# Four of eight gate units between the steps of the SSM input stage

## The diff under test

Gate units 0 to 3 are computed in halves, one half in each of the eight steps of the SSM input stage, behind the step's two w_mod units and ahead of the product of the step before; units 4 to 7 stay behind the steps. The halves use banks 6 and 7 in place of 4 and 5, and the sums of w_mod move from banks 3, 6 and 7 to 2 and 3. Units 2, 3 and 4 are loaded, rounded and split among the w_mod units. The recurrence still starts when all eight steps are done.

```diff
--- before.py
+++ after.py
@@ -53,8 +53,8 @@
 PREP_SIN = 5
 PREP1 = 6
 MODS = [(0, 0), (0, 1), (0, 3), (0, 4), (0, 2), (0, 5), (1, 0), (1, 1), (1, 2), (1, 3), (1, 4), (1, 5)]
-MOD_SUM = (0, 1, 4, 5, 2, 3, 2, 3, 2, 3, 2, 3)
-MOD_COL = (2, 3, 6, 7, 6, 7, 6, 7, 6, 7, 6, 7)
+MOD_SUM = (0, 1, 4, 5, 2, 2, 2, 2, 2, 2, 2, 2)
+MOD_COL = (2, 3, 6, 7, 3, 3, 3, 3, 3, 3, 3, 3)
 MOD_ROW = (0, 1, 2, 2, 2, 3, 2, 3, 2, 3, 2, 3)
 KIND = {0: 0, 1: 1, 3: 2, 4: 3}
 PI_PARTS = (6.28125, 0.0019353071693331003, 1.0253131677018246e-11)
@@ -162,8 +162,9 @@
                 mods(8 + 4 * hf, 12 + 4 * hf)
             rows(("q", l, hf), w, 4 * hf, 4, 0, 512)
         for i in range(8):
-            if i == 2:
-                mods(16 * (l + 1), 16 * (l + 2))
+            if i in (2, 3, 4):
+                m0 = 16 * (l + 1)
+                mods(m0 + (0, 4, 10)[i - 2], m0 + (4, 10, 16)[i - 2])
             rows(("gate", l, i), w, 0, 8, 1280 + 256 * i, 256)
         rows(("glu", l), a["w_glu"][l], 0, 4, 0, 512)
         for nb in range(2):
@@ -589,22 +590,26 @@
                         ins = nc.tensor.transpose(bank(b)[:, j * P:(j + 1) * P], QS[:, t, j * P:(j + 1) * P], EYE)
                     banks.end(ins, ("qT", l, t))
 
+            def gate_half(l, i, f):
+
+                c0 = 0 if l == 0 else CTX
+                w = unit(("gate", l, i))
+                key = ("gate", l, i, f)
+                banks.begin(pe, key, 6 + f)
+                for k in range(KT):
+                    ins = mm3(bank(6 + f)[:, 0:N - c0], lambda x, q: w[q][:, k, f * P:(f + 1) * P],
+                              lambda x, q: HT[:, x, k, c0:N], k == 0, k == KT - 1)
+                if f == 0:
+                    banks.end(ins, key)
+                else:
+                    banks.end_unit(ins, key, U[("gate", l, i)])
+
             def gates(l):
-                c0 = 0 if l == 0 else CTX
-                for i in range(8):
-                    if i == 1:
+                for i in range(4, 8):
+                    if i == 5:
                         gate_rows(l)
-                    w = unit(("gate", l, i))
                     for f in range(2):
-                        key = ("gate", l, i, f)
-                        banks.begin(pe, key, 4 + f)
-                        for k in range(KT):
-                            ins = mm3(bank(4 + f)[:, 0:N - c0], lambda x, q: w[q][:, k, f * P:(f + 1) * P],
-                                      lambda x, q: HT[:, x, k, c0:N], k == 0, k == KT - 1)
-                        if f == 0:
-                            banks.end(ins, key)
-                        else:
-                            banks.end_unit(ins, key, U[("gate", l, i)])
+                        gate_half(l, i, f)
 
             def attention(l):
                 banks.released(pe, ("kT", l))
@@ -702,6 +707,7 @@
                             banks.end(ins, ("gt", l, q, r))
                         for m in range(2 * q, 2 * q + 2):
                             mod_unit(m0 + m)
+                        gate_half(l, q // 2, q % 2)
                     if q >= 1:
                         p = q - 1
                         for r in range(2):
@@ -1141,6 +1147,18 @@
                     banks.wait(act, ("uc", l, q))
                     banks.release(nc.scalar.activation(UC[:, 8 * q:8 * q + 8, :].rearrange("p a b -> p (a b)"),
                                                        banks_t[6 + q % 2][:, :], ACT.Copy), ("uc", l, q))
+                def gate_out(i, f):
+                    banks.wait(act, ("gate", l, i, f))
+
+                    if i == 0:
+                        act.wait_ge(u_stored[f], 32 * (l + 1))
+                    else:
+                        act.wait_ge(g_stored[f], 16 * (8 * l + i))
+                    banks.release(nc.scalar.activation(STG[:, f, c0:N], banks_t[6 + f][:, 0:N - c0], ACT.Sigmoid),
+                                  ("gate", l, i, f))
+                    banks.released(act, ("gate", l, i, f))
+                    act.dma_start(gscr[l, 2 * i + f, :, c0:N], STG[:, f, c0:N]).then_inc(g_stored[f], 16)
+
                 for q in range(9):
                     if q < 8:
                         if q >= 2:
@@ -1160,22 +1178,17 @@
                             ACT.Copy).then_inc(v_fwd, 1)
                     if q % 2 == 1:
                         mod_copy(4 * (l + 1) + q // 2)
-
-                for i in range(8):
+                    if q in (2, 4, 7):
+                        round_to(U[("gate", l, q // 2 + 1)])
+                    if q >= 1:
+                        gate_out((q - 1) // 2, (q - 1) % 2)
+
+                for i in range(4, 8):
                     round_to(U[("gate", l, i)] + 2)
                     for f in range(2):
-                        banks.wait(act, ("gate", l, i, f))
-
-                        if i == 0:
-                            act.wait_ge(u_stored[f], 32 * (l + 1))
-                        else:
-                            act.wait_ge(g_stored[f], 16 * (8 * l + i))
-                        banks.release(nc.scalar.activation(STG[:, f, c0:N], banks_t[4 + f][:, 0:N - c0], ACT.Sigmoid),
-                                      ("gate", l, i, f))
-                        banks.released(act, ("gate", l, i, f))
-                        if (i, f) == (1, 0):
+                        gate_out(i, f)
+                        if (i, f) == (5, 0):
                             gate_rows(l)
-                        act.dma_start(gscr[l, 2 * i + f, :, c0:N], STG[:, f, c0:N]).then_inc(g_stored[f], 16)
 
                 act.wait_ge(ld_sink, 16 * (l + 1))
                 pairs = att_pairs(l)
@@ -1688,6 +1701,8 @@
                         v_back(l, q - 2)
                     if q >= 3 and q % 2 == 1:
                         mod_columns(4 * (l + 1) + q // 2 - 1)
+                    if q in (3, 5):
+                        split_to(U[("gate", l, q // 2 + 1)])
                 v_back(l, 6)
                 v_back(l, 7)
                 mod_columns(4 * (l + 1) + 3)
```

## The computation

```python
h_l = _modulate(_rmsnorm(x, norm_g[l, 0]), mod_l[0], mod_l[1])
h_c = _modulate(_rmsnorm(xc, norm_g[l, 0]), mod_c[0], mod_c[1])
q_l, k_l, v_l, u_l, ga_l, gb_l = _split_proj(h_l @ w_in[l])
...
o_l = _latent_window_attention(q_lh, k_lh, v_l, k_c, v_c, attn_sink[l])
y_l, y_c = _bidir_ssm(u_l, u_c, a_bar, b_bar, c_mat, ssm_d[l], not last)
s_l = _glu(y_l, w_glu[l], b_glu[l])
m_l = (sigmoid(ga_l) * (o_l @ w_pa) + sigmoid(gb_l) * (s_l @ w_pb)) @ w_o
x = x + mod_l[2] * _rmsnorm(m_l, norm_g[l, 1])
```

## The kernel as it stood

| | |
|---|---|
| median of 3 runs | 2527.07 us (2525.0 to 2529.9) |
| profiled execution | 2528.34 us, span 2525.6 us |
| PE, DVE, ACT, POOL busy | 86%, 64%, 46%, 11% of the span |
| last instruction of the recurrence stage on POOL, layer 0 | ends at 338.3 us |
| last matmul of attention, layer 0 | ends at 377.0 us |
| recurrence stage on POOL, layer 1 | 1166.1 to 1293.0 us |
| w_split on DVE, L1412, 128x2048 | 2296 ns each, eight of them from 1164.2 to 1262 us |
| rounding on ACT, L1032, 128x2048 | 1915 ns each |
| w_mod unit in the steps of layer 1, waits for it in the chain | 5.39, 5.37 and 6.56 us |

### Its profile

One profiled execution on the slowest core, in us unless ns is written; L12 is line 12 of the kernel. 1 busy time (PEld: TensorE's weight loads), 2 busy tenths in 40 slices (PEclk: granted clock), 3 DMA queues, 4 the chain that ended last, 5 costly groups with the idle time before them and its releaser, 6 DMA issues.

```text
span 2525.6 us, 30375 instructions
## 1 busy us (share of the span) xinstructions
PE 2178.9 (86%) x11239; PEld 1751.9 (69%) x11239; DVE 1614.9 (64%) x1900; ACT 1161.9 (46%) x1134; POOL 283.1 (11%) x604
## 2 busy tenths in 40 slices
PE   4989966686999999589747569999999999999997
PEld 1657746575777877558546458888888888888885
DVE  3473365245355445564443468888888888888887
ACT  2223241324222222323413327777777777777775
POOL 2005830011000000004840100000000000000000
PEclk9979997897999999789867769999999999999998
DMA  8555201353322222267014439999999999999993
GB/s 265 194 206 204 92 1 45 111 179 82 103 67 85 99 85 99 71 213 240 28 30 140 167 111 364 336 365 335 362 336 363 335 371 328 371 327 371 328 372 121
DMA packets 247896, 524.32 MB, mean 208 GB/s; under 512 B 13352, under 2 KB 66432, under 8 KB 247808
## 3 DMA queue, kind: packets, MB, share of 16 engines
q1 hardware_dynamic: 231968, 487.69, 54.3%
q0 software_dynamic: 6736, 20.72, 2.8%
q10 hardware_dynamic: 9104, 14.72, 1.7%
HBM read 505.75 MB, written 13.14 MB: 205 GB/s over the span
## 4 chain that ended last, share of the span: by engine, by line
PE 69%; DVE 11%; ACT 5%; POOL 5%; issue 4%; DMA 4%; SPq 2%; DVEq 0%; ACTq 0%; POOLq 0%
PE bank L451 59%; DMA raw<-in_w_mod 2%; ACT split L1032 2%; PE bank L483 2%; SPq L2203 2%; PE bank L880 1%; DVE split L1412 1%; POOL recur_tmp L2111 1%; POOL ssm_state L2113 1%; POOL recur_tmp L2108 1%; POOL recur_tmp L2109 1%; PE bank L713 1%; PE bank L909 1%; DVE block_in_f L1890 1%; DVE norm_tmp L1579 1%
## 5 line engine op out<-in xcount | busy, mean ns | idle before, releaser
L1412 DVE TENSOR_TENSOR split<-raw,split 128x2048 fp32r<-128x2048 f32 x221 | 506.0, 2296 | 357.2 <-ACT split L1032 357.0
L451 PE MATMUL bank<-split,block_in 128*128 128x512 f32 x2688 | 639.0, 394 | 8.2 <-DVE block_in L1417 8.2
L451 PEld LDWEIGHTS bank<-split,block_in 128*128 128x128 f32 x2688 | 502.0, 188 | 118.0 <-issue 14.7
L1032 ACT ACTIVATE split<-raw 128x2048 fp32r<-128x2048 f32 x221 | 423.1, 1915 | 246.7 <-PE bank L451 239.0
L451 PE MATMUL bank<-HT,split 128*128 128x512 f32 (+1 forms) x1824 | 382.7, 372 | 7.4 <-DVE HT L1417 3.7
L451 PEld LDWEIGHTS bank<-HT,split 128*128 128x128 f32 x1824 | 322.1, 192 | 65.7 <-DVE HT L1417 4.1
L451 PE MATMUL bank<-split,block_hidden 128*128 128x512 f32 x1344 | 314.7, 390 | 0.0
L451 PEld LDWEIGHTS bank<-split,block_hidden 128*128 128x128 f32 x1344 | 251.7, 188 | 51.9
L451 PE MATMUL bank<-split,HT 128*128 128x512 f32 (+1 forms) x816 | 177.7, 380 | 30.1 <-DVE HT L1417 25.2
L451 PEld LDWEIGHTS bank<-split,HT 128*128 128x128 f32 x816 | 146.5, 200 | 63.3 <-DVE HT L1417 26.2
L451 PE MATMUL bank<-split,hidden 128*128 128x512 f32 x528 | 130.8, 406 | 16.2 <-DVE YA L1867 15.4
(11 more groups left out here) (330 smaller groups left out, 2363.2 us busy)
## 6 DMA issues: line engine op xcount, KB each, us to landing
raw<-in_w_exp_up SPq DMA_DIRECT2D x56, 1024.0 KB, 5.6
raw<-in_w_mod SPq DMA_DIRECT2D x48, 1024.0 KB, 6.6
raw<-in_w_exp_down SPq DMA_DIRECT2D x48, 1024.0 KB, 5.9
raw<-in_w_exp_gate SPq DMA_DIRECT2D x40, 1024.0 KB, 5.8
raw<-in_w_in SPq DMA_DIRECT2D x26, 1024.0 KB, 5.1
exp_small<-in_w_exp_gate SPq DMA_DIRECT2D x24, 1024.0 KB, 6.4
exp_tok<-in_w_exp_gate SPq DMA_DIRECT2D x24, 1024.0 KB, 5.8
exp_x<-in_w_exp_up SPq DMA_DIRECT2D x24, 1024.0 KB, 7.2
```

The costliest lines, as they stand in the source:

```text
L451: ins = nc.tensor.matmul(outp, lhs(x, w), rhs(x, w), start=start and j == 0, stop=stop and j == 2)
L1032: nc.scalar.activation(split[:, slot, 0, :], src, ACT.Copy).then_inc(w_round, 1)
L1412: V_.tensor_tensor(split[:, slot, 1, :], src, split[:, slot, 0, :].bitcast(F), ALU.subtract).then_inc(w_split, 1)
```

## Forecast, written ahead of the run

Layer 0's recurrence was taken to stay hidden, while in layer 1 the recurrence's end sets the read-out. Layer 0 nothing plus layer 1 15 us, less a few us from a steadier clock, gave 2539 us, range 2521 to 2554.

## Measured

New time over old: 1.0155, so slower.

The changed kernel takes 2567.95 us (median of 4 runs, 2565.18 to 2568.03) against 2528.47 us for the kernel before: 39.5 us slower, a ratio of 1.0155 with a 95% interval of 1.0141 to 1.017. The profiled execution took 2567.88 us, with a span of 2565.1 us.

The account below looks back on a forecast made before the run.

Parts of the forecast that it names:

- the sum over the eight steps: Steps of layer 0: 13 us hidden against 9 us of stall and 4 us of split wait, in sum nothing.
- 13 us a layer: Eight steps, each layer: gate halves hide in about 10 us of TensorE idle time, a higher clock adding a few us.
- About 9 us lost: Ring of three raw slots: unit 2's late rounding and split delay the mod unit three places on, about 9 us.
- The split of unit 4: Behind the eight steps: TensorE waits for the split of unit 4, 4 us.
- Layer 0 as nothing: Layer 0: terms sum to nothing, recurrence moves some 40 us and just stays hidden; a steadier clock may give a few us.
- The steps of layer 1 ending 20 us later: Layer 1: eight halves of 24 us, less 13 hidden, plus 9 of stall, end the steps 20 us later.
- The recurrence gets 4 to 5 us back from two fewer splits: Layer 1 recurrence: two fewer VectorE splits lengthen GpSimd's instructions, each by some 2 us, giving 4 to 5 us back.
- Work that moves ahead of the recurrence in layer 1 is paid for: Layer 1: the read-out starts about 15 us later and TensorE waits idle, the gates having left that time.
- The way to the other side: No raw-slot stall, both layers' steps absorb 18 us: layer 0 gains 18, layer 1 loses 3, 2512 us; chance of faster 0.15.
- The gates of layer 1 as ending at 1211.7 us: Layer 1 before the change: the gates take 48 us under the recurrence, from 1164.2 to 1211.7.

## Review

### Why the prediction was wrong

The main cause of the 39.5 us: a gate unit loaded among the mod units holds one of three raw slots until it is rounded and split, and this makes TensorE wait 9.4 and 9.5 us in step 3 of the eight steps of the SSM input stage, once in each layer, and slows the matmuls right behind; splitting that one unit a step earlier brought the changed kernel from 2568 to 2542 us. The other third is the recurrence of layer 1: it starts when the steps end, and its end sets the read-out. With the slot wait removed the kernel was still 12 us slower than before. With half of layer 1's recurrence removed as well it took 2509 us, and the kernel before with that cut 2510 us; measured each against the kernel before on its own chip, the changed one is 6 us slower, which is at the edge of what these runs can tell, so a rest of some us stays open. The forecast was 2539 us, slower, in a range up to 2554. The direction was right, and so were both mechanisms, the slot wait and the recurrence. The step that failed is the sum over the eight steps: two of its terms were mis-sized, the time hidden in the steps and the price of the slot wait, and the change in both layers came out wrong by them.

- **"13 us a layer" hidden in the steps: this failed.** I took all the idle time of the steps (8.0 and 9.8 us) as room for the gates and some us of a rising clock on top. In the changed kernel the steps grew by 52.0 and 32.1 us for halves that take 48.3 and 25.4 us, so on balance nothing was hidden. With the slot wait removed, the steps grew by 35.2 and 19.3 us for halves of 45.9 and 25.6 us: 10.7 and 6.3 us were hidden, and 7.8 and 9.2 us in a second trace with that wait removed, some 17 us over both layers and not 26. Of the idle time only the waits for transfers were filled, 3.2 and 5.2 us before the change. Another 4.6 us are waits at the sums of the w_mod rows, for ScalarE's copies behind the last product, and 1.0 us is the wait for VectorE before step 0; all 5.6 us are there after the change as before. The rising clock was real where the slot wait was gone: the instructions other than the halves took 1.4 to 8.0 us less than before. The granted clock over the steps of layer 1 was 0.83 before the change, 0.81 and 0.86 in two traces with the slot wait, 0.86 and 0.92 in two without it. TensorE's waits in the steps of layer 1 (in all, times, the longest), before the change and then in the changed kernel with the earlier split:

```profile
PE bank L483 <- DMA raw<-in_w_mod: 5.2, 4, 2.6
PE bank L496 <- ACT mod_rows L1051: 4.6, 4, 1.2
PE bank L701 <- DVE in_mats_pre L1685: 1.0, 1, 1.0
```

```profile
PE bank L497 <- ACT mod_rows L1057: 4.6, 4, 1.2
PE bank L706 <- DVE in_mats_pre L1698: 1.1, 1, 1.1
PE bank L484 <- DMA raw<-in_w_mod: 0.2, 1, 0.2
```

- **"About 9 us lost" in the raw-slot stall: the mechanism was right, the size was not.** The wait itself was 9.4 and 9.5 us. Its whole price in the steps (late against earlier split) was 16.9 us in one pair of traces and 11.1 us in another for layer 0, and 12.9 and 12.0 us for layer 1, in part because the clock behind it was lower: the two w_mod units and the gate half of step 3 took 12.0 us at a granted clock of 0.64 behind the wait, and 7.9 us at 1.00 without it. Loaded alone among the mod units, with no gate product in the steps, unit 2 made the steps 15.8 and 11.2 us longer and the kernel 22 us slower. The Trainium skill says in "TensorE: Matmul & The Clock Gate", section "HAM oscillation — how this bites in real kernels", that a wait for a transfer lets TensorE be throttled again, so that the next matmuls start cold. The trace agrees: the eight matmuls behind the wait took 1.94 us, against 1.07 at the higher level, 2.4 GHz.
- **The split of unit 4, 4 us behind the steps: right**, 4.60 us and 4.28 us. In layer 1 it costs nothing, since TensorE waits for GpSimd later anyway.
- **Layer 0 as nothing, with a few us back from a steadier clock: wrong, by the two terms above.** It cost 12.3 us up to the first step of layer 1, 1.3 of them there before its own first step. The recurrence there did stay hidden: it moved 51 us, to 389.3 us, and TensorE was at the lag products (which prepare the read-out) until 404.
- **The steps of layer 1 ending 20 us later: wrong**, they grew by 32.1 us: 25.4 us of halves plus 6.7, where I had 24 less 4. Less the 4 us that the recurrence got back (below), this gives the 28 us by which layer 1 lengthened up to its read-out, where the forecast had 15.
- **The recurrence gets 4 to 5 us back from two fewer splits: right.** From the last step to the read-out 128.7 us became 124.6 us, with six splits under it instead of eight. GpSimd's instructions take 0.35 us, and 2.25 to 2.40 us where a split of VectorE lies over them. The Trainium skill says in "SBUF — State Buffer", section "Who interferes with whom", that a VectorE instruction with two inputs in SBUF contends with a GpSimd instruction that reads SBUF, and that the port pair they share is an exclusive lock. The trace agrees: in these rows of the changed kernel's timeline, layer 1, GpSimd's instruction begins 0.25 us after the split and ends 0.2 us after it.

```profile
1235.30 2.44 DVE L1425 TENSOR_TENSOR split<-raw,split 128x2048 fp32r<-128x2048 f32 x1 [2.81 <-ACT split L1038]
1235.55 2.40 POOL L2124 TENSOR_TENSOR recur_tmp<-a_chunk,ssm_state 128x64 f32<-128x64 f32 x1
...
1238.03 0.32 POOL L2126 TENSOR_TENSOR recur_tmp<-recur_tmp 128x64 f32<-128x64 f32 x1
```

- **Work that moves ahead of the recurrence in layer 1 is paid for, since TensorE then waits idle: right.** The gate products that used to fill TensorE's time under the recurrence were gone from there, and its wait for GpSimd went from 16.7 to 30.9 us. With the earlier split it was 36.1 us: what TensorE saved behind the steps went into that wait.
- **The way to the other side, no raw-slot stall and 18 us absorbed in each layer's steps, 2512 us:** with the stall removed the kernel was still 12 us slower, not faster. Some 17 us were absorbed over both layers together, not 36, and the later recurrence of layer 1 outweighed what layer 0 gained: in that trace layer 1 began 7 us earlier than before the change and its read-out started 8.4 us later.
- **The gates of layer 1 as ending at 1211.7 us:** the trace has 1211.9, which changes nothing.

### What to carry to other kernels

Before work is moved into the gaps of a stage, ask what starts when that stage ends: here a serial recurrence did, and in the layer where it set the next start, 32 us added ahead of it came back as 28 us at the end, while the same work behind the stage had stood under the recurrence, with TensorE still waiting 16.7 us afterwards. In a ring with an in-order load queue, look at how each kind of unit gives its slot back; one unit that is freed two engines later than its neighbours stalls the unit a ring's length on, and one step of lead time for the rounding and the split was worth 26 us. Count as room for new matmuls the waits for transfers, not those for a result of the stage itself, and price a TensorE wait by the clock behind it as well as by its length.

### What the runs showed of the hardware

A wait of 9.4 us for a transfer cost more than 9.4 us. Behind it two w_mod units and a gate half of layer 0 took 12.04 us at a granted clock of 0.64; without it the same instructions took 7.93 us at 1.00. Over all eight steps of layer 0 the price was 11 us in one pair of traces and 17 us in another: in the latter, the same 544 matmuls kept PE busy 98.28 us at a granted clock of 0.86 with the wait, and 91.15 us at 0.94 without it.

GpSimd's 128x64 instructions of 0.35 us took 2.25 to 2.40 us where a VectorE instruction of two SBUF inputs, 2.3 us long, lay over them.

Executions of one kernel on one chip differed by more than I had counted on: the changed kernel with the cut recurrence ran from 2532.5 to 2545.9 us in ten, the kernel before from 2525.1 to 2533.7 us in thirteen. A difference of 5 us read from two single traces of this kernel is no finding; the two pairs for the price of the wait in layer 0, 11 and 17 us, differ by as much.
